# The order of the weight splits of qa and of the compression's blocks in the even mixer

## The edit

On ScalarE and VectorE the splits of qa 0, qa 1 and qa 2 (pieces 3, 4 and 5) move forward, in between the evictions of vc, ks, vs and kw and the rotations. VectorE makes the first compression's blocks (`dve_cut` 0) ahead of the rotation of ks, where they stood after the doubled copy of kw, and the second's (`dve_cut` 1) ahead of the rotation of qa 0. No instruction is added or taken away, and TensorE's and the loads' orders stay.

```diff
@@ -1700,19 +1700,20 @@
         act_even_raw(ACT, "kc", 0)
         act_ev_piece(ACT, 2)
         act_product(ACT, ("even", "vc"), ev_raw[:, 1, :], P, S)
+        act_ev_piece(ACT, 3)
         act_even_raw(ACT, "ks", 0)
+        act_ev_piece(ACT, 4)
         for i in range(NT):
             act_product(ACT, ("even", "vs", i), vsw[:, i, 0:P], P, P)
         act_even_raw(ACT, "kw", 0)
+        act_ev_piece(ACT, 5)
         for i in range(NT):
             act_product(ACT, ("even", "vw", i), vsw[:, i, P:2 * P], P, P)
         for i in range(NT):
             ACT.activation(ev_gates[:, i, :], psum[:, product_at["even", "vw", i], P:P + 24], ACTF.Exp, scale=-1.0).then_inc(*even_gate.tick(i))
-        act_ev_piece(ACT, 3)
-        act_ev_piece(ACT, 4)
-        for j in range(2):
-            act_ev_piece(ACT, 5 + j)
-            act_even_raw(ACT, "qa", j)
+        act_even_raw(ACT, "qa", 0)
+        act_ev_piece(ACT, 6)
+        act_even_raw(ACT, "qa", 1)
         for j, name in enumerate(("ck", "cv")):
             act_even_raw(ACT, "qa", j + 2)
             ACT.wait_ge(*even_pe[name])
@@ -1792,22 +1793,22 @@
         dve_even_rotate(DVE, "kc", 0)
         dve_ev_piece(DVE, 2)
         dve_doubled(DVE, "kc", kvc[:, 0, :, :], ev_raw[:, 0, :], rot_done["even", "kc", 0])
+        dve_ev_piece(DVE, 3)
         dve_doubled(DVE, "vc", kvc[:, 1, :, :], ev_raw[:, 1, :], product_out["even", "vc"])
+        dve_ev_piece(DVE, 4)
+        dve_cut(DVE, 0)
         dve_even_rotate(DVE, "ks", 0)
         dve_doubled(DVE, "ks", ksd, ev_raw[:, 2, :], rot_done["even", "ks", 0])
+        dve_ev_piece(DVE, 5)
         DVE.wait_ge(*even_gate[1])
         DVE.tensor_scalar(flat(ev_gates), flat(ev_gates), 1.0, None, ALU.add).then_inc(*even_sig.tick("sum"))
         DVE.wait_ge(*even_sig["sum"])
         DVE.reciprocal(flat(ev_gates), flat(ev_gates)).then_inc(*even_sig.tick("done"))
-        dve_ev_piece(DVE, 3)
         dve_even_rotate(DVE, "kw", 0)
-        dve_ev_piece(DVE, 4)
         dve_doubled(DVE, "kw", kwd, ev_raw[:, 0, :], rot_done["even", "kw", 0])
-        dve_ev_piece(DVE, 5)
-        dve_cut(DVE, 0)
+        dve_cut(DVE, 1)
+        dve_ev_piece(DVE, 6)
         dve_even_rotate(DVE, "qa", 0)
-        dve_ev_piece(DVE, 6)
-        dve_cut(DVE, 1)
         for j in range(1, 4):
             dve_even_rotate(DVE, "qa", j)
         DVE.wait_ge(*even_pe["kcd"])
```

## The program it belongs to

```python
def _even_mixer(h, w_in, w_out, pos_k, pos_v, ck_w1, ck_w2, cv_w1, cv_w2, cos_p, sin_p):
    q_a, kc, vc, ks, vs, kw, vw, gates, q_b, k_b, v_b = _split(h @ w_in, EVEN_IN_SPLITS)
    q_a = _partial_rope(heads(q_a), cos_p, sin_p)          # 512 columns: four tiles of 128
    kc, ks, kw = [_partial_rope(heads(t), cos_p, sin_p) for t in (kc, ks, kw)]
    gates = jax.nn.sigmoid(gates)
    # kc and vc are cut into overlapping blocks of 32 tokens, pos is added, then silu(flat @ w1) @ w2
    o_a = _nsa(q_a, kc, vc, ks, vs, kw, vw, gates, pos_k, pos_v, ck_w1, ck_w2, cv_w1, cv_w2)
    o_b = _dilated_mixture(_partial_rope(q_b), _partial_rope(k_b), v_b)
    return jnp.concatenate([o_a, o_b], axis=-1) @ w_out
```

## Where the time went without the edit

| what | value |
|---|---|
| time, median of 3 runs | 2468.12 us (2466.85 to 2479.38) |
| profiled execution, its own time | 2468.07 us |
| its span in the profile | 2466.8 us |
| TensorE busy (PE) | 2341.7 us, 95% |
| VectorE busy (DVE) | 1411.4 us, 57% |
| ScalarE busy (ACT) | 1181.1 us, 48% |
| chain that ended last, by engine | PE 88%, DVE 6%, ACT 3% |
| share of the chain in the split products (line 1525) | 2% |

### One profiled run, no edit

How to read it: one execution, slowest core, us unless ns; L and a number is a source line. 1 busy time by engine, 2 the same in 40 slices (tenths; PEclk the granted TensorE clock), 3 DMA queues, 4 the chain that set the end, 5 groups by cost and what they waited for, 6 DMA issues and landing times.

```text
span 2466.8 us, 30891 instructions
## 1 busy us (share of the span) xinstructions
PE 2341.7 (95%) x12426; PEld 1914.0 (78%) x12426; DVE 1411.4 (57%) x2117; ACT 1181.1 (48%) x1944; POOL 33.7 (1%) x50
## 2 busy tenths in 40 slices
PE   7999999999999999999999899989899999989998
PEld 6888576778878885767788788777788788757886
DVE  5653874466566537753656665555565565535665
ACT  5543544455454535544545454425554455445553
POOL 0001000000000010000000000000000000000000
PEclk9999999999999999999999999989999999999999
DMA  7662423266656634233566466431466566504663
GB/s 221 191 211 89 170 102 104 104 193 181 196 163 182 198 124 143 98 114 125 171 192 200 141 192 186 156 103 69 129 204 193 166 182 199 168 35 128 199 186 111
DMA packets 446117, 383.59 MB, mean 156 GB/s; under 512 B 12557, under 2 KB 376090, under 8 KB 445850
## 3 DMA queue, kind: packets, MB, share of 16 engines
q1 hardware_dynamic: 445706, 380.58, 49.8%
q10 hardware_dynamic: 272, 1.05, 0.1%
HBM read 380.54 MB, written 1.05 MB: 155 GB/s over the span
## 4 chain that ended last, share of the span: by engine, by line
PE 88%; DVE 6%; ACT 3%; issue 1%; POOL 1%; DMA 0%; ACTq 0%
PE psum L446 26%; PE psum L469 18%; PE psum L451 14%; PE psum L718 7%; PE psum L710 6%; PE psum L572 3%; PE psum L1289 2%; PE psum L1525 2%; PE psum L679 1%; PE psum L632 1%; DVE arena_r L408 1%; PE psum L701 1%; DVE hat L283 1%; PE psum L892 1%; PE psum L299 1%
## 5 line engine op out<-in xcount | busy, mean ns | idle before, releaser
L446 PE MATMUL psum<-arena_r 128*128 128x512 f32 x2816 | 709.5, 394 | 4.4 <-ACT arena_r L403 4.4
L446 PEld LDWEIGHTS psum<-arena_r 128*128 128x128 f32 x2816 | 520.6, 190 | 108.6 <-DVE arena_r L314 8.5
L469 PE MATMUL psum<-arena_r 128*128 128x512 f32 x2112 | 513.1, 392 | 6.5 <-DVE arena_r L518 6.5
L469 PEld LDWEIGHTS psum<-arena_r 128*128 128x128 f32 x2112 | 385.2, 188 | 82.6 <-issue 9.7
L408 DVE TENSOR_TENSOR arena_r<-gu_w,arena_r 128x1024 fp32r<-128x1024 f32 x352 | 429.2, 1222 | 7.6 <-ACT arena_r L403 7.6
L451 PEld LDWEIGHTS psum<-arena_r 128*128 128x128 f32 x2816 | 384.8, 191 | 27.5
L486 ACT ACTIVATE arena<-psum 128x512 f32<-128x512 f32 x176 | 105.1, 597 | 625.5 <-PE psum L451 625.5
L511 DVE TENSOR_TENSOR arena<-psum,arena 128x512 f32<-128x512 f32 x176 | 121.7, 691 | 492.5 <-ACT arena L486 492.1
L451 PE MATMUL psum<-arena_r 128*128 128x256 f32 x2816 | 393.2, 283 | 0.0
L403 ACT ACTIVATE arena_r<-gu_w 128x1024 fp32r<-128x1024 f32 x352 | 368.7, 1050 | 0.0
L419 DVE TENSOR_TENSOR arena_r<-dn_w,arena_r 128x1024 fp32r<-128x1024 f32 x176 | 214.5, 1219 | 3.5 <-ACT arena_r L414 3.5
(11 more groups left out here) (290 smaller groups left out, 2212.6 us busy)
## 6 DMA issues: line engine op xcount, KB each, us to landing
gu_w<-in_ffn_w_gate SPq DMA_DIRECT2D x176, 512.0 KB, 4.0
gu_w<-in_ffn_w_up SPq DMA_DIRECT2D x176, 512.0 KB, 5.4
dn_w<-in_ffn_w_down SPq DMA_DIRECT2D x176, 512.0 KB, 5.9
ring<-in_w_in SPq DMA_DIRECT2D x14, 2048.0 KB, 8.5
ring<-in_cross_wk SPq DMA_DIRECT2D x4, 2048.0 KB, 9.1
ring<-in_cross_wv SPq DMA_DIRECT2D x4, 2048.0 KB, 7.9
ring<-in_w_out SPq DMA_DIRECT2D x4, 2048.0 KB, 8.9
ring<-in_cross_wq SPq DMA_DIRECT2D x4, 2048.0 KB, 8.1
```

The costliest lines, as they stand in the source:

```text
L446: PE.matmul(psum[:, g, :], gu_hi_t[:, s, j, k * P:(k + 1) * P], flat(hT_parts[:, k, :, :]), start=(k == 0), stop=False, skip_group_check=True)
L469: t = PE.matmul(psum[:, ACC[2 * i + half], :], l[:, s, i * P:(i + 1) * P], r[:, s, half * 512:(half + 1) * 512], start=(b == 0 and p == 0) ...
```

## Timing with the edit

About level: a run takes 0.47% less time than it did.

The changed kernel takes 2457.47 us (median of 12 runs, 2455.22 to 2460.69), the kernel before 2468.32 us (12 runs). The medians lie 10.9 us (0.44%) apart. The ratio of the two sets of runs is 0.9953, with a 95% interval from 0.9944 to 0.9962: a gain of 0.47%.

The account below looks back on a forecast made before the run. The prediction took the kernel as bound by TensorE, busy for 95% of the span. Pauses removed (6.2 us) plus products at full clock (4.4 us) gave 10.6 us: 2468.1 - 10.6 = 2457.5 us, between 2455.5 and 2463.0.

Parts of the forecast that it names:

- a gain within 0.5%: Whole kernel: time within 0.5% of before, chance 0.74, against 0.22 for faster and 0.04 for slower by over 0.5%.
- clock term: At qa 0 and qa 1: products at full clock save (5.49 - 2.86) + (4.63 - 2.86) = 4.4 us.
- The two pauses go: TensorE's standstills after vw and after qa 0, waiting for late splits, both vanish: 4.10 + 2.10 = 6.2 us.
- The products run at full clock: Without the pauses qa 0 and qa 1 fall from 5.49 and 4.63 us to 2.86 each: 4.4 us.
- The blocks: First compression blocks on VectorE: ready at about 1607 us, before TensorE asks for qa 2 at about 1618; no separate size.
- The strongest way to the other side: Clock falls to 0.54 even without pauses through 16 us of qa 2, qa 3 and compressions: ends at about 2477 us.
- All that follows moves forward as a whole: Behind qa 0 and qa 1: the saving lies on the chain that sets the end, so everything shifts by 10.6 us.

## Afterwards

### Why the prediction was right, and what it left out

The forecast was 2457.5 us and the time is 2457.47; a gain within 0.5% was the case given most weight. The main cause of the measured outcome is that TensorE no longer stands still ahead of qa 0 and qa 1, the first two tiles of qa, because their weight splits are made earlier, and that its clock stays up there. From the end of the values vw to the start of qa 2 the chain took 17.33 us before and takes 6.61 us now, 10.7 us less. Over the runs, of the 10.9 us about 5.8 are waiting (the span at full clock falls from 2422.5 to 2416.7 us) and about 5 to 5.6 are clock (the part of the span lost to the low clock falls from 44.6 or 45.3, in two sets of runs, to 39.7 us). That the forecast was met to 0.03 us is luck: its clock term was read from one execution, and two effects outside its sum nearly cancel.

- **The two pauses go: right.** The prediction took 4.10 and 2.10 us of standstill away. In the changed kernel TensorE is busy for 6.60 of the 6.60 us of qa 0 and qa 1; by the runs the waiting saved is 5.8 us. With the split of qa 0 alone moved, the first pause goes, the second stays at 2.10 us, and the kernel takes 2461.27 us: each pause costs by itself.
- **The products run at full clock: right, with a size taken from one trace.** They take 2.87 and 2.88 us, down from 5.49 and 4.63, as counted (4.4 us). For qa 0, that the standstill lowers the clock and not the place is shown by extra matmuls put into the pauses of the kernel before: the splits stay late, yet the granted clock is 1.00 and the product takes 3.13 us. It is still 0.26 us slower than in the changed kernel, at the same clock; there it follows other matmuls without a gap, here it starts behind a wait. For qa 1 the same is not shown: with only the blocks moved, and a pause of 2.10 us left open, it took 3.14 us at 1.00 in the traced execution, and qa 0 took 4.58. From such a trace the prediction would have counted 2.0 us where it counted 4.4. How much the clock alone is worth in the whole time isn't settled: with all pauses filled the kernel took 2467.69 us against 2468.08, an interval that reaches from a gain of 0.15% to a loss of 0.05%. The Trainium skill ("TensorE: Matmul & The Clock Gate", section "HAM oscillation — how this bites in real kernels") tells of a kernel whose wait for data ahead of each tile lets the clock be taken back, so that the next tile starts slow; this case agrees, with a clock of 0.54 behind the pause of 4.10 us.
- **The blocks: left without a price.** The prediction counted that the first blocks are ready in time (it said 1607 us, and they were at 1605.8), but gave the whole gain to the splits and asked nothing of a late block. With the splits moved and the blocks left where they were, the kernel took 2469.47 us: the gain was gone in six of ten runs, and the other four kept it (2458.48 to 2462.43 us). In the one trace, of a run of 2468.37 us, TensorE, now early, stands still for only 1.28 us ahead of qa 2, but the clock is 0.50 from 1.5 us after the restart, through the rest of qa 2, qa 3 and the compressions. They take 23.8 us, and about 13.2 at full clock. With TensorE kept busy in those 1.3 us by matmuls that nothing reads, the clock was 1.00 and the kernel took 2459.43 us in five runs, none above 2460.74, though on another chip. So the splits make the gain, and the moved blocks keep it from being lost in most runs; alone the moved blocks gave nothing measurable (2468.12 us).
- **The strongest way to the other side: not what the change did, but real.** The prediction feared that the clock would stay down through qa 2, qa 3 and the compressions even without pauses. Without a pause it doesn't (1.00 there in the changed kernel). Behind the pause of 1.28 us it did in the trace and, by the times, in six of ten runs; behind one of 1.06 us ahead of qa 2, in the trace with the first two pauses filled, it stayed at 1.00.
- **All that follows moves forward as a whole: only about.** Things outside the sum nearly cancel in the two profiles. The scores of the compression, 29 small matmuls behind qa 3, fell from 5.38 to 3.81 us, since the clock came down later there. By the last product of the values vb the changed kernel is 13.0 us ahead (its 7.08 us start at 1705.90, in the kernel before at 1718.89), of which 0.7 us were there before qa 0, at kw (1603.17 against 1603.83). At the end it is only 10.5 ahead (2466.8 - 2456.3). What was given back lies in stages that the change doesn't touch; which falls of the clock took it was not isolated.

### What to carry to other kernels

Price a pause of the engine that bounds the kernel by what runs behind it, not by its own length: here two pauses of 6.2 us together cost 10.9 us, and with one of 1.28 us six runs of ten took on average 11.3 us more than the other four. Read such a price from more than one execution. When one producer on an in-order engine is moved forward, look for the next thing that the freed engine will ask for, and move that too; and where a pause can't be removed, a few matmuls that nothing reads can be cheaper than leaving TensorE idle, if the profile shows a falling clock behind it. Ahead of qa 2 they took the median from 2469.47 to 2459.43 us; with all pauses of the kernel before filled, no gain could be measured (2467.69 against 2468.08 us). Half of such a change measured alone can show nothing (the blocks), or hide the whole gain (the splits).

### What the runs showed of the hardware

- With the splits moved and the blocks left, TensorE stood still for 1.28 us, ran again at 1.00 for 1.5 us, and then had half clock for 23.5 us, busy for all of them. The stretch mixes split matmuls of 256 columns with compression matmuls of 30 columns. In the changed kernel, where no pause stands ahead of it, it keeps 1.00 to its end; here, once at 0.50, it did not come back before its end. In the kernel before, qa 0 and qa 1, split matmuls alone, came back to 1.00 near the end of each product (at 1620.9 and 1627.7 us). Why the mixed stretch doesn't is open.
- The clock does not only fall while TensorE stands still. In the kernel before it fell once inside the pause of 4.10 us, at 1614.1, and once at 1624.3, when qa 1 had been running for 0.8 us behind the pause of 2.10 us. With only the blocks moved, the same pause of 2.10 us had no fall behind it in the trace, and qa 1 took 3.14 us.
- The same program does not always meet it. With the blocks put back, six of ten runs took 2468.37 to 2473.14 us at a granted clock of 0.977 to 0.981 over the span, four took 2458.48 to 2462.43 at 0.982 to 0.984. The Trainium skill ("TensorE: Matmul & The Clock Gate", section "What's actually happening") says that the number of matmuls that run at the low clock changes from run to run of one kernel; the granted clocks of these ten runs agree.
- The granted clock has two levels in all the traces, 1.2 and 2.4 GHz; cut finely enough, the rows have 1.00 or 0.50 but for the moment of a change. A 0.53 or 0.54 is the mean of a stretch that is nearly all at the lower one.
